# Reordering the mixer's steps and the closing waits of a one-core decoder layer

## What was changed

The first tile's split goes ahead of the turning of the memory tokens. The projection of the memory values (`mv`) goes behind that of the values (`v`). Both copies of the turned probabilities are made by ScalarE, and each of the two matmuls behind them waits for its own. The waits on the constants that GpSimd makes are moved to where VectorE and TensorE use them. The splits of the branch outputs and the sigmoids of the gates are placed between the units of `b00` and `b01`; the first unit of `b00` waits for the parts of the attention output one by one, and its banks are rotated by one. At the end each engine reads the largest count ahead of its wait for the last scatter, and GpSimd does without that wait.

```diff
-    order = ["mk", "q", "k", "qm", "mv", "v", "cc", "cx", "cb", *EARLY_GATES, "b00", "b01", "b10", "g11", "b11",
+    order = ["mk", "q", "k", "qm", "v", "mv", "cc", "cx", "cb", *EARLY_GATES, "b00", "b01", "b10", "g11", "b11",
...
-    steps += [("rms", "m"), ("turn", "m"), ("split", 0)]
+    steps += [("rms", "m"), ("split", 0), ("turn", "m")]
-    for g in ("mk", "q", "k", "qm", "mv", "v"):
+    for g in ("mk", "q", "k", "qm", "v", "mv"):
...
-    steps += [("ochunk", SBH // 2 - 1), ("sig", 0), ("osplit", 1), ("sig", 1), ("osplit", 2), ("sig", 2)]
+    steps += [("ochunk", SBH // 2 - 1), ("sig", 0)]
+    amid = {("b00", 0): ("osplit", 1), ("b00", 1): ("osplit", 2), ("b00", 2): ("sig", 1), ("b01", 1): ("sig", 2)}
     for g in order[order.index("b00"):]:
         for part in units(g):
             steps += part
+            if part[-1][1:] in amid:
+                steps.append(amid[part[-1][1:]])
...
-        BANK[_g, _c] = _side + _c
+        BANK[_g, _c] = _side + (_c + (_g == "b00")) % 4
@@ end of TensorE's program @@
+            pe.wait_ge(most_ready, 1)
+            many = pe.value_load(most[0:1, 0:1], min_val=0, max_val=SEQ)
             pe.wait_ge(y_out, 16 * E)
-            many = pe.value_load(most[0:1, 0:1], min_val=0, max_val=SEQ)
@@ end of GpSimd's program (ScalarE, VectorE and SyncE are edited as TensorE is) @@
-            pool.wait_ge(y_out, 16 * E)
             pool.wait_ge(most_ready, 1)
             many = pool.value_load(most[0:1, 0:1], min_val=0, max_val=SEQ)
@@ ScalarE, mturn @@
-                    act.activation(pT[:, 0, :], ps[:, 6, :], ACT.Copy).then_inc(mt_act, 1)
+                    for m in range(MT):
+                        act.activation(pT[:, m, :], ps[:, 6 + m, :], ACT.Copy).then_inc(mt_act, 1)
@@ TensorE @@
-            pe.wait_ge(made_dve, 1)
...
-                    if g[0] == "b":
+                    if g[0] == "b" and (g, c) != ("b00", 0):
                         pe.wait_ge(osplit_done, SBH // 2 + int(g[1]))
...
                     for k in range(4):
+                        if (g, c) == ("b00", 0):
+                            pe.wait_ge(osplit_done, k + 1)
...
                 elif kind == "mout":
-                    pe.wait_ge(mt_act, h + 1)
-                    pe.wait_ge(mt_dve, h + 1)
                     for m in range(MT):
+                        pe.wait_ge(mt_act, MT * h + m + 1)
@@ VectorE @@
-            dve.wait_ge(made, MADE)
-            dve.tensor_copy(down[:, :], downf[:, :]).then_inc(made_dve, 1)
...
+                    if which == "m":
+                        dve.wait_ge(made, MADE)
+                        dve.tensor_copy(down[:, :], downf[:, :]).then_inc(made_dve, 1)
...
-                elif kind == "mturn":
-                    dve.tensor_copy(pT[:, 1, :], ps[:, 7, :]).then_inc(mt_dve, 1)
```

More of the change, by code:

```diff
@@ L151 @@
     for _c in range(GROUPS[_g][2]):
-        BANK[_g, _c] = _side + _c
-        FREED_BY[_g, _c] = _last.get(_side + _c)
-        _last[_side + _c] = (_g, _c)
+        BANK[_g, _c] = _side + (_c + (_g == "b00")) % 4
+        FREED_BY[_g, _c] = _last.get(BANK[_g, _c])
+        _last[BANK[_g, _c]] = (_g, _c)
 WIDTH = [SEQ - P * i for i in range(NT)]
@@ L323, in build @@
         nsq_ready, ssum_done, nm_ready, ny_ready, normed = (sem(x) for x in ("nsq_ready", "ssum_done", "nm_ready", "ny_ready", "normed"))
-        ms_done, mneg_ready, mexp_done, mprob_ready, mt_done, mt_act, mt_dve, mo_done, om_saved = (
-            sem(x) for x in ("ms_done", "mneg_ready", "mexp_done", "mprob_ready", "mt_done", "mt_act", "mt_dve", "mo_done", "om_saved"))
+        ms_done, mneg_ready, mexp_done, mprob_ready, mt_done, mt_act, mo_done, om_saved = (
+            sem(x) for x in ("ms_done", "mneg_ready", "mexp_done", "mprob_ready", "mt_done", "mt_act", "mo_done", "om_saved"))
         z_done, log_done, sp_done, sph_done, spl_done, c_done, w_done, av_done, o_saved = (
@@ L518, in experts_sync @@
             sp_.wait_ge(most_ready, 1)
+            many = sp_.value_load(most[0:1, 0:1], min_val=0, max_val=SEQ)
             sp_.wait_ge(y_out, 16 * E)
-            many = sp_.value_load(most[0:1, 0:1], min_val=0, max_val=SEQ)
             with sp_.If(many > BLK):
@@ L622, in routing_act @@
             iterations(act, body)
-            act.wait_ge(y_out, 16 * E)
             act.wait_ge(most_ready, 1)
             many = act.value_load(most[0:1, 0:1], min_val=0, max_val=SEQ)
+            act.wait_ge(y_out, 16 * E)
             with act.If(many > BLK):
@@ L939, in routing_dve @@
             iterations(dve, body)
+            dve.wait_ge(most_ready, 1)
+            many = dve.value_load(most[0:1, 0:1], min_val=0, max_val=SEQ)
             dve.wait_ge(y_out, 16 * E)
-            many = dve.value_load(most[0:1, 0:1], min_val=0, max_val=SEQ)
             with dve.If(many > BLK):
@@ L1307, in _ @@
                     if h:
-                        pe.wait_ge(mt_act, h)
-                        pe.wait_ge(mt_dve, h)
+                        pe.wait_ge(mt_act, MT * h)
                     for m in range(MT):
@@ L1343, in _ @@
                     h, = x
+                    if h == 0:
+                        pe.wait_ge(made_dve, 1)
                     for n, pair in enumerate(((3, 2), (1, 0))):
@@ L1437, in _ @@
                             dve.wait_ge(sig_done, EARLY_GATES.index("g" + g[1:]) + 1)
+                        if x == ("b01", 0):
+                            dve.wait_ge(osplit_done, SBH // 2 + 2)
                         if i == 0:
```

## The computation

```python
h = rms_norm(x, mix_norm_g)                       # x: (1, 512, 1024) float32
q_sb, k_sb, v_sb, cb, cc, cx, q_mem, gates = split(h @ w_in)
q_sb, k_sb = rms_norm per head (8 heads x 64)
o_sb   = stick_breaking_attention(q_sb, k_sb, v_sb)
o_conv = cb * conv3(cc * cx)                      # 512 channels, width 3
mem_n  = rms_norm(mem, mem_norm_g)                # mem: (1, 256, 1024)
k_m, v_m = split(mem_n @ w_mem_kv)                # keys normed per head
o_mem  = softmax(q_mem @ k_m.T) @ v_m             # 4 heads x 128, q_mem normed per head
g = sigmoid(gates)                                # three branches
x = x + (g0 * (o_sb @ w_br_sb) + g1 * (o_conv @ w_br_conv) + g2 * (o_mem @ w_br_mem)) @ w_o
x = x + moe_ffn(rms_norm(x, ffn_norm_g), ...)     # 32 experts, top 4, clamped SwiGLU
```

## Baseline

| what | value |
|---|---|
| median of 3 runs | 1732.85 us (1729.52 to 1733.1) |
| profiled execution, own time and span | 1729.1 us, 1727.2 us |
| TensorE (PE) busy | 1664.8 us, 96% |
| VectorE (DVE), ScalarE (ACT), GpSimd (POOL) busy | 77%, 62%, 11% |
| chain that ended last | PE 92%, DVE 4%, ACT 2% |
| split of one tile, ACT then DVE, mean | 1910 ns, 2313 ns |
| turning of the memory tokens, on ACT and on DVE | 11.97 to 15.37 us, 12.47 to 15.88 us |
| last scatter issued; median landing of the last two | 1713.48 us; 5.4 us |

### Its profile

How to read it: one execution, slowest core, us unless ns; L and a number is a source line. 1 busy time by engine, 2 the same in 40 slices (tenths; PEclk the granted TensorE clock), 3 DMA queues, 4 the chain that set the end, 5 groups by cost and what they waited for, 6 DMA issues and landing times.

```text
span 1727.2 us, 22271 instructions
## 1 busy us (share of the span) xinstructions
PE 1664.8 (96%) x7767; PEld 1347.4 (78%) x7767; DVE 1329.0 (77%) x1043; ACT 1071.9 (62%) x966; POOL 198.1 (11%) x181
## 2 busy tenths in 40 slices
PE   6999999999999799999999999999999999999995
PEld 5768767677888668888888888888888888888884
DVE  5773544345344789999989998999899999999994
ACT  6553225462233457777777777777777777777773
POOL 3100000000000002111111111211121112111210
PEclk9999999999999699999999999999999999999998
DMA  7323221103242589999999999999999999999992
GB/s 262 106 72 100 74 73 49 49 25 103 93 146 102 199 322 369 384 372 382 386 385 367 383 386 376 368 381 392 380 370 377 391 385 368 383 384 386 370 379 90
DMA packets 104408, 473.66 MB, mean 274 GB/s; under 512 B 11136, under 2 KB 11536, under 8 KB 71600
## 3 DMA queue, kind: packets, MB, share of 16 engines
q1 hardware_dynamic: 94624, 448.69, 68.4%
q0 software_dynamic: 8592, 20.24, 4.9%
q10 hardware_dynamic: 1152, 4.19, 0.6%
HBM read 464.68 MB, written 17.17 MB: 279 GB/s over the span
## 4 chain that ended last, share of the span: by engine, by line
PE 92%; DVE 4%; ACT 2%; issue 1%; POOL 0%; DMA 0%; POOLq 0%; DVEq 0%; ACTq 0%
PE ps L722 40%; PE ps L1264 22%; PE ps L744 20%; PE ps L1336 1%; PE ps L697 1%; PE ps L1349 1%; PE ps L704 1%; DVE el L806 1%; PE ps L1360 1%; DVE wl L1416 1%; PE ps L1223 1%; PE ps L710 1%; PE ps L1275 0%; PE ps L1301 0%; PE ps L1320 0%
## 5 line engine op out<-in xcount | busy, mean ns | idle before, releaser
L806 DVE TENSOR_TENSOR el<-ring,eh 128x2048 fp32r<-128x2048 f32 x384 | 860.5, 2284 | 78.5 <-ACT eh L545 75.8
L545 ACT ACTIVATE eh<-ring 128x2048 fp32r<-128x2048 f32 x384 | 728.9, 1917 | 150.0 <-PE ps L722 94.0
L722 PE MATMUL ps<-eh,xh 128*128 128x512 f32 x1024 | 279.4, 395 | 2.5 <-DVE xl L884 2.0
L722 PE MATMUL ps<-el,xh 128*128 128x512 f32 x1024 | 275.8, 392 | 0.0
L722 PE MATMUL ps<-eh,xl 128*128 128x512 f32 x1024 | 275.0, 391 | 0.0
L722 PEld LDWEIGHTS ps<-eh,xh 128*128 128x128 f32 x1024 | 189.8, 188 | 50.8 <-issue 9.1
L722 PEld LDWEIGHTS ps<-el,xh 128*128 128x128 f32 x1024 | 193.3, 189 | 40.9
L722 PEld LDWEIGHTS ps<-eh,xl 128*128 128x128 f32 x1024 | 193.1, 189 | 40.2
L744 PE MATMUL ps<-eh,ah 128*128 128x512 f32 x512 | 160.7, 395 | 2.1 <-ACT yo L581 2.1
L1416 DVE TENSOR_TENSOR wl<-ring,wh 128x2048 fp32r<-128x2048 f32 x40 | 92.5, 2313 | 90.3 <-ACT wh L1105 90.3
L744 PE MATMUL ps<-eh,al 128*128 128x512 f32 x512 | 157.9, 390 | 0.0
(11 more groups left out here) (270 smaller groups left out, 1796.1 us busy)
## 6 DMA issues: line engine op xcount, KB each, us to landing
ring<-in_w_gate_up_dram SPq DMA_DIRECT2D x256, 1024.0 KB, 9.6
ring<-in_w_down_dram SPq DMA_DIRECT2D x128, 1024.0 KB, 9.2
ring<-in_w_in_dram SPq DMA_DIRECT2D x26, 1024.0 KB, 5.1
ring<-in_w_mem_kv_dram SPq DMA_DIRECT2D x4, 1024.0 KB, 8.1
ring<-in_w_o_dram SPq DMA_DIRECT2D x4, 1024.0 KB, 5.0
xm<-in_x_dram SPq DMA_DIRECT2D x4, 512.0 KB, 10.6
ring<-in_w_br_sb_dram SPq DMA_DIRECT2D x2, 1024.0 KB, 5.1
ring<-in_w_br_conv_dram SPq DMA_DIRECT2D x2, 1024.0 KB, 5.6
```

Of the source, the lines that this page charges most:

```text
L545: act.activation(eh[:, n % BUFS, :], ring[:, slot_of(e, n), :], ACT.Copy).then_inc(w_hi, 1)
L722: mm = pe.matmul(ps[:, n, :], x_[:, k, :], w_[:, k % BUFS, 512 * n:512 * n + 512], start=False, stop=(k == GU - 1 and z_ == 2))
L806: dve.tensor_tensor(el[:, n % BUFS, :], ring[:, slot_of(e, n), :], eh[:, n % BUFS, :].bitcast(F32), ALU.subtract).then_inc(w_lo, 1)
```

## Measured

Run time went down by 1.3%.

The changed kernel takes 1709.23 us (median of 4 runs, 1707.99 to 1710.77), against 1732.86 us before, so the medians lie 23.6 us apart. The ratio of the runs is 0.9873, with a 95% interval of 0.9857 to 0.9888: 22 us faster, between 19.4 and 24.8. The forecast was 1719.6 us, 13.2 us faster, in a range of 1714.5 to 1725.

The account below looks back on a forecast made before the run. TensorE, busy for 96% of the span, was taken to bound the kernel, so only its idle time could be won. Terms 1.4 + 5.0 + 0.7 + 4.7 + 1.4 = 13.2 us, from 1732.85, gave 1719.6 us, range 1714.5 to 1725.

Parts of the forecast that it names:

- The end: End of program: value reads ahead of the last scatter's wait, GpSimd closing beside it; 1.4 us won, bound 8 us.
- The level: Whole kernel: the time before, 1732.85 us, from which the forecast subtracted its summed gain of 13.2 us.
- Start: First projection: splitting the first tile before the turning lets TensorE start near 18.2 us, not 19.64; 1.4 us won.
- Memory values last: Mixer projections: a four-chunk value tile hides the 3.62 us stall at 125.47 us; with half-pace matmuls, 5.0 us won.
- Second copy of the probabilities: Behind the convolution: ScalarE copies early, removing a 2.27 us wait, but VectorE's output save then delays; 0.7 us credited.
- Branches: Branch products: the 2.26 us wait at 378.40 and 2.62 us wait at 392.15 both go; 4.7 us won.
- The strongest way to be slower: Mixer: stalls move to shortened memory-value tiles and after spread splits, half pace follows, first tile late; 1739 us, slower 0.02.

## Looking back

### Why the prediction was wrong

The direction and four of the five mechanisms were right, but 13.2 us were forecast and some 22 us measured. Two steps failed: the gain at the end of the program was put at 1.4 us and is about 4.7, and nothing was put down for the router, which gained 4.5 us. A third thing, the level that the forecast subtracted from, is likely to hold the rest.

**Main cause of the outcome.** More than half of the gain is that TensorE does the same work with fewer stalls in the mixer. Of the 18.2 us between the two profiled spans, 5.6 come from projecting the memory values behind the values and 5.0 from spreading the splits of the branch outputs. Undoing these one at a time on the changed kernel brought each stall back: with the memory values ahead of the values again it was 5.1 us slower by the medians (4.8 by the ratios to the kernel before), with the branch splits in one block again 3.5 us (2.9 by the ratios, within the noise of the two intervals). The rest comes from the end of the program (4.7 us in the trace) and from the router's clock (4.5 us), with 1 us from the start; set against these are 2.6 us lost in the convolution and the stick-breaking attention, where some matmuls ran at half pace.

**The end: the term that was mis-sized.** The forecast took 1.4 us for reading the count ahead of the wait for the last scatter and for GpSimd closing beside it, for lack of a row. It is about 4.7 us. The new end alone, on the old mixer, made the kernel 4.2 to 8.7 us faster. From the last scatter's issue to the end of the span it takes 12.3 us before and 7.6 us after; with GpSimd's wait away and the reads in their old place it is 7.8 us, and with the reads ahead but GpSimd's wait kept it is 11.1 us. So the reads are worth 1.2 us where GpSimd waits and 0.2 us where it doesn't, and its wait is worth 3.5 to 4.5 us. A hint stood in the profile: the scatter lands 5.5 us after its start, at 1719.0 us, and the span ends 8.2 us later, with no busy engine. The forecast named these 8 us as the bound, and credited only a sixth of them. That GpSimd closes more slowly than the four other engines, and without its wait does so beside the landing, fits the traces of both kernels and of the six variants, but it isn't visible as instructions in any of them, so it is argued and not shown.

**The router: a term that was missing.** The forecast held that only TensorE's idle time can be won, and let the time won in the mixer pass through the router unchanged. In the kernel before, three of the four groups of 16 logit matmuls ran at the clock's lower level, 1.2 GHz, and took 3.4 to 3.6 us each; after, they took 1.9 to 2.3 us. This goes with one part of the change, the second copy of the turned probabilities moved from VectorE to ScalarE. With both copies on ScalarE, all else of the mixer as before, and the reads of the count moved at the end, the groups took 1.9 to 2.0 us and the router was 5.4 us shorter. In the three kernels without that move (the kernel before, the new end alone, the new start with GpSimd's wait away) the second to fourth groups took 2.7 to 3.6 us and the router 49.5 to 50.3 us; in all five with it the pace was full up to the last group and the router took 44.7 to 45.1 us. These are one trace of each kernel.

What differs ahead of it is small. ScalarE takes up its copy of the second turned block 0.30 us after VectorE's result in the kernel before and 0.03 us after it in the changed kernel, and TensorE idles 0.29 us or not at all ahead of the second group. In the kernels without the move the clock falls 0.3 to 1.0 us after that group begins, in those with it 5.9 to 8.5 us after. That the gap causes the fall was not tested, and two readings speak against the gap alone: in the kernel before, a longer gap of 0.83 us ahead of 553.76 us was followed by no fall, and in the changed kernel the clock fell at 558.6 us after 4 us in which TensorE was busy all the time. By the Trainium skill, "TensorE: Matmul & The Clock Gate", section "Part 1: The HAM clock gate", the gate is set by how busy TensorE has been recently. The fall right behind the 0.29 us gap is in line with that; the other two readings do not fit it alone.

Why four instructions more in ScalarE's stream, over 300 us earlier, shift that copy was not shown either. One thing in the traces goes with it and was not tested: a small transfer of the kind "instruction" (queue q14), which lies at another place against the copy. In the changed kernel one is made at 550.5 us, 0.9 us ahead of the copy, and in all five kernels with the move it lies 0 to 0.9 us ahead; in the kernel before it is made at 565.1 us, and in all three without the move 4.2 to 4.5 us behind. So the loading of code is a candidate.

**The level.** The forecast worked from one trace and subtracted from the median. The trace of the kernel before was of an execution of 1729.1 us, at the fast edge of its runs (1729.1 to 1735.3). That trace has no low clock between 130 and 560 us; the traces of the changed kernel and of all six variants have 3 to 10 us of it. So it is likely, though not shown on any of the slower executions themselves, that 3 to 4 us of the median before were such drops, which its trace lacked. The changed kernel's trace, at 1710.77 us, is in turn of the slowest of its runs, 1.5 us above their median. So the 18.2 us between the two profiled spans are less than the 23.6 us between the medians.

Point by point for the rest:

- *Start, 1.4 us forecast*: TensorE's first projection came 1.73 us earlier (17.91 against 19.64 us), as the split ran at 10.48 us where 10.4 was forecast, ahead of the turning. More of its first matmuls ran at half pace (48 of them take 8.10 us, against 7.37), so 0.95 us is left. Right in mechanism, and a little too high.
- *Memory values last, 5.0 us*: measured 5.6 us in the trace and 4.8 to 5.1 us by putting the old order back. Right: the stall of 3.6 us and the half pace behind it went, and came back with the old order.
- *Second copy of the probabilities, 0.7 us in the mixer*: the credit assumed that the stall moves on to the save of the output. It did: 2.27 us became 1.86 us, behind the same convolution work on VectorE. In the changed kernel's trace half-pace matmuls followed and this stretch lost 1.0 us, where 0.7 us of gain were forecast. In the trace of the old mixer with only the two copies on ScalarE it won 0.6 us (43.78 us against 44.34 from the end of the second score to the end of the fourth). The copy's larger effect was in the router, and that was not seen.
- *Branches, 4.7 us*: 5.0 us in the trace, both waits gone. Putting the block of splits back cost 2.9 to 3.5 us; the second wait returned as 1.0 us only, as the lower clock (0.66 of full speed from 375 to 380 us) stretched the products ahead of it.
- *The strongest way to be slower* did not occur: the shortened tiles of the memory values and the tile behind the spread splits caused no wait at all.

### What to carry to other kernels

Price the end of a program as a stage of its own: the time from the last store's issue to the end of the span, with no engine busy, is what can be won there, and one engine's last wait can hold several microseconds of it, as GpSimd's did here. Where TensorE bounds the kernel, count a removed stall with the half-pace matmuls that follow it, and check which later stretches (small matmuls, short gaps) already run at the lower clock: here one gained 4.5 us, and the gain goes with an edit over 300 us ahead of it. Compare the profiled execution's time with the runs before subtracting from it: here it was 3.8 us below the median.

### What the runs showed of the hardware

- The granted clock of TensorE also fell to its lower level, 1.2 GHz, for some 3 us where TensorE was busy all the time (320 to 330 us in the changed kernel, with mean clocks of 0.80 and 0.85, and in four more of the eight traces between 235 and 350 us), mostly at another place. In the changed kernel it cost 1.5 us. By the Trainium skill, "TensorE: Matmul & The Clock Gate", section "Part 1: The HAM clock gate", activity releases the throttle; these stretches, busy for 10.0 of 10.0 us, don't agree with that alone.
- A stall of about 2 us was followed by half pace in some executions and not in others: the 1.86 us one at 213 us in the changed kernel was, while the 2.27 us one of the kernel before, ending at 217.73 us, was not. The 3.6 us stall at the memory values was followed by it in all five traces that had it.
- GpSimd's last wait on a transfer cost 3.5 to 4.5 us at the end of the program. The four other engines kept the same wait throughout, and the time from the last scatter's issue to the end was still 7.5 to 7.9 us without GpSimd's, against 11.1 to 12.3 us with it.
